# Down projection of a two-FFN encoder layer as a 2x2 block product of seven products (Strassen), added straight into the residual

## What was changed

With the hidden tiles and the model features cut into two halves each, and the tokens into two, the down projection becomes a 2x2 block product: seven products M1 to M7 of 4 output tiles and 11 hidden tiles, in the order M2, M6, M1, M3, M5, M4, M7. Each finished product tile is added, with a factor of +0.5 or -0.5, straight into the one or two blocks of H that it belongs to. The hidden tiles are computed in the order 0, 11, 1, 12, ..., so that a pair (f, f + 11) is there after two; VectorE makes five block sums or differences of each pair, and seven rows of half the tokens go to DRAM in place of the two tiles. The rows of a product are read back, into one of two sets of 11 tiles, while the product two before it ends. The weights of five of the seven products are sums or differences of two blocks: both blocks are loaded and VectorE adds them. A weight unit is three hidden tiles by two output tiles (the last of four is two by two), there are 56 units per FFN in a ring of four, and the ring lies in the memory of the gate and up weights. The second half of the tokens is now the one that is finished first, and the order of the tiles in the norms, in the stores and in the first product after the FFN follows that. The core of the diff:

```diff
-F_GROUPS = ((0, 1, 2, 3), (4, 5, 6, 7), (16, 17, 18, 19), (8, 9, 10, 11), (12, 13, 14, 15), (20, 21))
-F_ORDER = [f for g in F_GROUPS for f in g]
-F_EIGHTS = (tuple(range(0, 8)), tuple(range(8, 16)), tuple(range(16, NF)))
-DOWN_UNITS = [(0, (d, d + 1), g) for d in range(0, KD, 2) for g in F_GROUPS]
-DOWN_UNITS += [(1, (d, d + 1), g) for d in range(0, KD - 2, 2) for g in F_GROUPS]
-DOWN_UNITS += [(1, (d,), g) for d in (KD - 2, KD - 1) for g in F_EIGHTS]
-DOWN_STEPS = [(u, h, d, f) for u, (h, ds, fs) in enumerate(DOWN_UNITS)
...
+PAIRS = NF // 2
+F_GROUPS = ((0, 1, 2), (3, 4, 5), (6, 7, 8), (9, 10))
+F_TILES = (((0, 1), (2, 3), (16, 17), (18, 19), (4, 5), (20, 21), (6, 7), (22, 23), (36, 37), (38, 39), (32, 33)),
+           ((34, 35), (8, 9), (10, 11), (24, 25), (26, 27), (12, 13), (14, 15), (28, 29), (30, 31), (40, 41), (42, 43)))
+DOWN = ("M2", "M6", "M1", "M3", "M5", "M4", "M7")
+DOWN_X = {"M6": 0, "M2": 1, "M3": 2, "M1": 3, "M7": 4, "M4": 5, "M5": 6}
+DOWN_W = {"M1": ((0, 0), 1, (1, 1)), "M2": ((1, 0), 1, (1, 1)), "M3": ((0, 0),), "M4": ((1, 1),),
+          "M5": ((0, 0), 1, (0, 1)), "M6": ((1, 0), -1, (0, 0)), "M7": ((0, 1), -1, (1, 1))}
+DOWN_INTO = {"M1": ((0, 0, 0.5), (1, 1, 0.5)), "M2": ((1, 0, 0.5), (1, 1, -0.5)), "M3": ((0, 1, 0.5), (1, 1, 0.5)),
+             "M4": ((0, 0, 0.5), (1, 0, 0.5)), "M5": ((0, 0, -0.5), (0, 1, 0.5)), "M6": ((1, 1, 0.5),), "M7": ((0, 0, 0.5),)}
+DH = KD // 2
+DOWN_UNITS = [(s, dp, g) for s in range(len(DOWN)) for dp in range(DH // 2) for g in range(len(F_GROUPS))]
+NUNIT = len(DOWN_UNITS)
+DOWN_STEPS = [(u, s, d, f) for u, (s, dp, g) in enumerate(DOWN_UNITS) for d in (2 * dp, 2 * dp + 1) for f in F_GROUPS[g]]
...
+DRING = 4
...
+X_AHEAD = ((0, 1), (2,), (3, 4), (5,), (6, 7), (8,), (9,), (10,))
+K_ORDER = (4, 5, 6, 7, 0, 1, 2, 3)
+T_ORDER = list(range(NCH // 2, NCH)) + list(range(NCH // 2))
+HALF_SUMS = {33: [(0, 0)], 34: [(0, 1)], 35: [(0, 2)], 36: [(0, 3)], 37: [(0, 4)], 38: [(0, 5)], 40: [(0, 6)], 41: [(0, 7)],
+             48: [(1, 0)], 49: [(1, 1)], 50: [(1, 2)], 51: [(1, 3)], 52: [(1, 4)], 53: [(1, 5)]}
+FINAL = {43: ["sums"], 45: [5], 47: [6], 49: [7], 51: [8], 53: [9]}
...
+def ff_tile(n):
+
+    return n // 2 + PAIRS * (n % 2)
...
-        hidden = [nc.dram_tensor(f"hidden{i}", [NF, P, T], F32, kind="Internal").ap() for i in range(2)]
+        hidden = [nc.dram_tensor(f"hidden{i}", [PAIRS, P, 7, HALF], F32, kind="Internal").ap() for i in range(2)]
...
-                for u, (h, ds, fs) in enumerate(DOWN_UNITS):
+                        sp.dma_start(by_k(AR[:, buf, :]), cols(w)[:, :, ff_tile(m) * P:(ff_tile(m) + 1) * P]).then_inc(loaded[b], 16)
+                for u, (s, dp, g) in enumerate(DOWN_UNITS):
+                    b = u % DRING
                     if u == 0:
                         sp.wait_ge(low_left, product_at(i, NF - 2, "P4") + 1)
-                    if u == 1:
+                    if u in (1, 2):
                         sp.wait_ge(low_left, product_at(i, NF - 1, "P4") + 1)
-                    src = w_down[0][fs[0] * P:(fs[-1] + 1) * P, ds[0] * P:(ds[-1] + 1) * P].rearrange("(c p) n -> p c n", p=P)
-                    load(DOWN_SLOTS[u], src, lambda v: v[:, 0:len(fs) * len(ds) * P].rearrange("p (c n) -> p c n", c=len(fs)))
+                    if u in (2, 3):
+                        sp.wait_ge(product_done, product_at(i, NF - 1, ("P3", "P4")[u - 2]) + 1)
+                    if u >= DRING:
+                        sp.wait_ge(step_done, i * NSTEP + UNIT_END[u - DRING])
+                    fs = F_GROUPS[g]
+                    for dst, (half, k) in zip((DA[b], DB[b]), DOWN_W[DOWN[s]][::2]):
+                        src = w_down[0][(PAIRS * k + fs[0]) * P:(PAIRS * k + fs[-1] + 1) * P,
+                                        (DH * half + 2 * dp) * P:(DH * half + 2 * dp + 2) * P]
+                        sp.dma_start(dst[:, 0:len(fs) * 2 * P].rearrange("p (c n) -> p c n", c=len(fs)),
+                                     src.rearrange("(c p) n -> p c n", p=P)).then_inc(down_loaded[b], 16)
...
+            def hidden_back(i, lo, s, f):
                 hw = (T - lo) // 2
-                a = lo + h * hw
-                pool.wait_ge(hidden_out[f % 2], 16 * (i * NF // 2 + f // 2 + 1))
-                pool.dma_start(tile_f(hid_low(f))[:, 0:hw], hidden[i][f][:, a:a + hw]).then_inc(hidden_in[group_of(f)], 16)
+                row = DOWN_X[DOWN[s]]
+                out = first_out if row < 2 else d12_out if row == 2 else pair_out
+                pool.wait_ge(out, 16 * (i * PAIRS + f + 1))
+                pool.dma_start(tile_f(hid_low(s, f))[:, 0:hw], hidden[i][f][:, row, 0:hw]).then_inc(hidden_in[s % 2][group_of(f)], 16)
...
+                for s in range(2, len(DOWN)):
+                    for f in range(PAIRS):
+                        pool.wait_ge(step_done, i * NSTEP + F_END[s - 2, f])
+                        hidden_back(i, lo, s, f)
...
+                def store_first(j):
+                    pool.wait_ge(first_made, i * PAIRS + j + 1)
+                    pool.dma_start(hidden[i][j][:, 0:2, 0:hw], QT[0][:, 0:2, 0:hw]).then_inc(first_out, 16)
+
+                def store_pair(j):
+                    pool.wait_ge(d12_made, i * PAIRS + j + 1)
+                    pool.dma_start(hidden[i][j][:, 2, 0:hw], QT[0][:, 3, 0:hw]).then_inc(d12_out, 16)
+                    pool.wait_ge(pair_made, i * PAIRS + j + 1)
+                    pool.dma_start(hidden[i][j][:, 3:7, 0:hw], QT[1][:, 0:4, 0:hw]).then_inc(pair_out, 16)
...
-                for n, (u, h, d, f) in enumerate(DOWN_STEPS):
-                    at_ = h * KD + d
-                    hd, fs = DOWN_UNITS[u][1:]
-                    begins, ends = n == 0 or DOWN_STEPS[n - 1][0] != u, n + 1 == UNIT_END[u]
-                    slot = DOWN_SLOTS[u]
-                    if begins:
-                        unit(slot)
+                for n, (u, s, d, f) in enumerate(DOWN_STEPS):
+                    at_ = s * DH + d
+                    fs = F_GROUPS[DOWN_UNITS[u][2]]
+                    b = u % DRING
+                    if n == 0 or DOWN_STEPS[n - 1][0] != u:
+                        pe.wait_ge(down_low, i * NUNIT + u + 1)
                         for what in FINAL.get(u, ()) if i else ():
                             if what == "sums":
                                 half_sums(0)
                             else:
                                 leave(what)
-                    first, last = f == DOWN_STEPS_OF[h, d][0], f == DOWN_STEPS_OF[h, d][-1]
+                    first, last = f == 0, f == PAIRS - 1
                     if first:
                         if at_ >= 3:
-                            pe.wait_ge(down_taken, i * 2 * KD + at_ - 2 if at_ < 2 * KD - 1 else i * 2 * KD + at_ - 1)
+                            pe.wait_ge(down_taken, i * NTAKE + at_ - 2 if at_ < NTAKE - 1 else i * NTAKE + at_ - 1)
                         else:
                             pe.wait_ge(chain_taken, taken_at(i, NF - 1, ("s167", "C12", "C21")[at_]) + 1)
                     if d in (0, 1):
-                        pe.wait_ge(hidden_left, (2 * i + h) * NF + F_ORDER.index(f) + 1)
+                        pe.wait_ge(hidden_left, (len(DOWN) * i + s) * PAIRS + f + 1)
                     bank = PAIR[DOWN_BANKS[at_]]
-                    col = (fs.index(f) * len(hd) + hd.index(d)) * P
-                    for wt, x in ((WH, tile_r(hid_high(f))), (WH, tile_r(hid_low(f))), (WL, tile_r(hid_high(f)))):
+                    col = (fs.index(f) * 2 + d % 2) * P
+                    for wt, x in ((DHI[b], tile_r(hid_high(s, f))), (DHI[b], tile_r(hid_low(s, f))),
+                                  (DAR[b], tile_r(hid_high(s, f)))):
                         for q in range(2):
                             opens = first and not seen.get(q)
                             seen[q] = True
-                            mm = nc.tensor.matmul(bank[:, q, 0:qw], wt[:, slot, col:col + P], x[:, q * qw:(q + 1) * qw],
-                                                  start=opens, stop=last and wt is WL)
+                            mm = nc.tensor.matmul(bank[:, q, 0:qw], wt[:, col:col + P], x[:, q * qw:(q + 1) * qw],
+                                                  start=opens, stop=last and wt is DAR[b])
...
+                def down_cast(u):
+                    b = u % DRING
+                    if W_PARTS[u] == 2:
+                        act.wait_ge(down_summed, i * W_SUMS[-1] + W_SUMS[u])
+                    else:
+                        act.wait_ge(down_loaded[b], 16 * (i * W_ALL[b] + W_LOADS[u]))
+                    if u < 2:
+                        act.wait_ge(low_left, product_at(i, NF - 1, ("P2", "P7")[u]) + 1)
+                    n = len(F_GROUPS[DOWN_UNITS[u][2]]) * 2 * P
+                    nc.scalar.activation(DHI[b][:, 0:n], DA[b][:, 0:n], ACT.Copy).then_inc(down_high, 1)
+
+                def hidden_high(s, f):
```

(207 more changed lines are left out.)

267 lines of the change are left out of this document (111 added, 156 removed).

## What the kernel has to compute

```python
def swiglu(x, w_gate, w_up, w_down):
    return (jax.nn.silu(x @ w_gate) * (x @ w_up)) @ w_down

h = h + FFN_RES * swiglu(rmsnorm(h, ffn1_norm), ffn1_w_gate, ffn1_w_up, ffn1_w_down)   # FFN_RES = 0.5
h = h + token_mixing(rmsnorm(h, mix_norm), w_in, ...)
h = h + FFN_RES * swiglu(rmsnorm(h, ffn2_norm), ffn2_w_gate, ffn2_w_up, ffn2_w_down)
y = rmsnorm(h, final_norm)[:, N_META:]
```

## Where the time went without the edit

| | before |
|---|---|
| time, median of 3 runs | 2605.31 us |
| span of the profiled execution | 2602.5 us |
| TensorE (PE) busy, matmuls | 2471.0 us (95%), 15731 |
| weight loads of TensorE (PEld) busy | 2356.8 us (91%) |
| VectorE (DVE) busy | 1632.8 us (63%) |
| ScalarE (ACT) busy | 767.5 us (29%) |
| read from HBM, written | 165.82 MB, 54.05 MB |
| chain that ended last, share of TensorE | 83% |
| in it: gate and up matmuls (L660), down matmuls (L696) | 39%, 23% |

### One profiled run, no edit

The page is one execution under the profiler, slowest core; times in us unless marked ns, Lnnn a source line. Parts: engine busy times, 40 slices in busy tenths (PEclk is TensorE's granted clock), DMA queues, the critical chain, the costliest instruction groups (busy, mean ns, idle before and its releaser), DMA issues.

```text
span 2602.5 us, 37030 instructions
## 1 busy us (share of the span) xinstructions
PE 2471.0 (95%) x15731; PEld 2356.8 (91%) x15731; DVE 1632.8 (63%) x1967; ACT 767.5 (29%) x1022; POOL 129.3 (5%) x233
## 2 busy tenths in 40 slices
PE   6999999999999999998989878979999999999998
PEld 5899999999999987887877757879999999999998
DVE  6866666666142358878788786387666666643522
ACT  6322222223132222333232333152222222331421
POOL 2000000002010000000000000100000000100000
PEclk9999999999999999999999988989999999999999
DMA  6222222218262311101011211302222122453421
GB/s 214 70 67 67 72 72 70 72 46 296 70 191 96 113 46 45 34 27 36 17 43 35 80 63 41 127 21 87 71 70 72 61 80 71 152 189 121 150 100 63
DMA packets 204579, 222.25 MB, mean 85 GB/s; under 512 B 7552, under 2 KB 182336, under 8 KB 204416
## 3 DMA queue, kind: packets, MB, share of 16 engines
q1 hardware_dynamic: 180848, 119.09, 15.0%
q0 software_dynamic: 23568, 100.81, 10.4%
HBM read 165.82 MB, written 54.05 MB: 84 GB/s over the span
## 4 chain that ended last, share of the span: by engine, by line
PE 83%; DVE 10%; ACT 3%; issue 2%; DMA 1%; SPq 0%; DVEq 0%; ACTq 0%
PE PS L660 39%; PE PS L696 23%; PE PS L566 15%; PE PS L744 2%; DVE COUT L2015 1%; DMA WR<-in_ffn_w_down 1%; DMA AR<-in_ffn_w_up 1%; DVE WL L1419 1%; ACT XB L1024 0%; DVE XEF L1580 0%; DVE SC L1954 0%; PE PS L617 0%; ACT FB L1227 0%; PE PS L770 0%; ACT Q L1227 0%
## 5 line engine op out<-in xcount | busy, mean ns | idle before, releaser
L660 PE MATMUL PS<-XB,AW 128*128 128x324 f32 (+1 forms) x5280 | 962.9, 312 | 23.2 <-DVE QT L1662 8.1
L660 PEld LDWEIGHTS PS<-XB,AW 128*128 128x128 f32 x5280 | 830.7, 190 | 24.9 <-issue 19.9
L1419 DVE TENSOR_TENSOR WL<-WR,WH 128x1024 fp32r<-128x1024 f32 (+1 forms) x135 | 153.5, 1138 | 407.8 <-ACT WH L1118 361.2
L696 PE MATMUL PS<-XB,WH 128*128 128x324 f32 (+1 forms) x2048 | 385.7, 310 | 5.4 <-DVE WL L1419 3.7
L696 PEld LDWEIGHTS PS<-XB,WH 128*128 128x128 f32 x2048 | 322.6, 188 | 6.4 <-DVE WL L1419 4.2
L660 PE MATMUL PS<-HR,AW 128*128 128x324 f32 (+1 forms) x1408 | 322.8, 310 | 0.0
L566 PE MATMUL PS<-XH,WH 128*128 128x512 f32 (+2 forms) x864 | 229.4, 374 | 8.6 <-DVE T L2028 6.1
L660 PEld LDWEIGHTS PS<-HR,AW 128*128 128x128 f32 x1408 | 237.5, 189 | 0.0
L696 PE MATMUL PS<-XB,WL 128*128 128x324 f32 (+1 forms) x1024 | 234.1, 310 | 0.0
L1118 ACT ACTIVATE WH<-WR 128x1024 fp32r<-128x1024 f32 (+1 forms) x96 | 94.9, 989 | 423.3 <-PE PS L696 410.9
L566 PE MATMUL PS<-XL,WH 128*128 128x512 f32 (+2 forms) x864 | 219.4, 363 | 0.0
(11 more groups left out here) (276 smaller groups left out, 2775.1 us busy)
## 6 DMA issues: line engine op xcount, KB each, us to landing
WR<-in_ffn_w_down SPq DMA_DIRECT2D x78, 512.0 KB, 3.8
AR<-in_ffn_w_gate SPq DMA_DIRECT2D x44, 512.0 KB, 3.8
AR<-in_ffn_w_up SPq DMA_DIRECT2D x44, 512.0 KB, 3.8
WR<-in_w_in SPq DMA_DIRECT2D x28, 512.0 KB, 3.9
hidden<-QT POOLq DMA_DIRECT2D x22, 648.0 KB, 3.4
hidden<-QT POOLq DMA_DIRECT2D x22, 640.0 KB, 3.5
XBF<-hidden POOLq DMA_DIRECT2D x32, 324.0 KB, 5.2
XBF<-hidden POOLq DMA_DIRECT2D x32, 320.0 KB, 5.0
```

What stands on the lines that cost most here:

```text
L660: mm = nc.tensor.matmul(PAIR[q_ % 3][:, q, 0:qw], w[:, slot, kk * P:(kk + 1) * P], x[:, q * qw:(q + 1) * qw], start=first, stop=kk == KH - ...
L696: mm = nc.tensor.matmul(bank[:, q, 0:qw], wt[:, slot, col:col + P], x[:, q * qw:(q + 1) * qw], start=opens, stop=last and wt is WL)
L1419: tt(WL[:, s, 0:n], WR[:, s, 0:n], WH[:, s, 0:n].bitcast(F32), ALU.subtract).then_inc(split_lo[s], 1)
```

## Expected

TensorE was taken as the limit, at a granted clock of 1.00. From 2605.3 us, 77.8 us of removed matmuls came off and about 4 us of waits were added: 2531.5 us, predicted as 2531, range 2522 to 2553.

## Measured

The edit cost 1.1% of the run time.

The changed kernel takes 2628.61 us (median, 2625.80 to 2631.56) against 2605.19 us for the kernel before in the same comparison: a ratio of 1.0106, 95% interval 1.0091 to 1.0121. It is 23 us slower (0.9 to 1.2%), where 74 us faster was forecast.

What follows compares the result with a forecast made beforehand.

Steps and rivals of the forecast that it cites:

- The matmuls removed: Down projections on TensorE: 264 matmuls less per FFN, at 148.3 and 146.4 ns, 77.8 us saved in all.
- VectorE's added work: Block sums raise VectorE from 0.67 to about 0.75 in gate and up; at most 28 us per 38.7 us down product.
- About 4 us of waits in all: Few waits, at the first units and last additions; loads asked for some 15 us before use, landing in 3.8 us.
- The stated risk: Loads queue behind hidden tiles, in-order VectorE passes delays on; 112 units each 0.8 us late: 90 us, 2617 us; slower 0.06.

## Looking back

### Why the prediction was wrong

**Main cause.** The change loses because VectorE's program puts the weight sum of the unit three ahead in front of the addition of a finished output tile. The sum's load has only just been asked for, VectorE waits for it, and TensorE finds no free PSUM pair. In the changed kernel TensorE waits 32.4 us and 27.9 us for that addition in the two down projections. With the addition put in front of the sum and nothing else changed, these waits are 7.7 and 3.6 us, and the kernel takes 2571.2 us in place of 2628.6; the kernel before takes 2601.8 beside it.

**The matmuls removed: right.** 264 matmuls less per FFN at 148.3 and 146.4 ns were to give 77.8 us. The profile counts 15203 matmuls after and 15731 before, 528 less. With the addition put in front of the sum, and the input tiles of the first three products and the residual asked for in the order of their use, the down projections last 286 and 284 us (601 to 887 and 2229 to 2513), 29 and 32 us less than before, of the 39 each that the matmuls are worth, and the kernel takes 2537.4 us.

**VectorE's added work: right.** It was to rise from 0.67 to 0.75 of the gate and up stretch: measured 193.78 / 260 = 0.745, and TensorE stays full there. In the down projection it was to stay under 28 us in 38.7; it is busy 195 us of 333, which is 27.9 us for each of the seven products. Its load was sized rightly; its place in the program was not.

**"About 4 us of waits in all": the step that failed.** It rested on a load being asked for about 15 us before TensorE uses it. But the first to use it is VectorE, whose sum stands in the same round of its loop as the request, 3.6 or 5.3 us of matmuls (24 or 36 at 148.3 ns), while the second block takes 4.7 us to land (median) and is issued 0.4 us behind the first; and whatever stands behind that sum in VectorE's program waits too. Measured: 42.1 and 37.4 us of waits on TensorE, where the kernel before has 2.6 and 2.8 us. Whether a load asked for one unit sooner would do as well as the new order was not run.

**The clock was left out of the sum.** The granted clock was 1.00 in the down projections before, and 0.93 and 0.94 in the changed kernel. In the first, 333 us less 42 us of waits leave 291 us for 1848 matmuls, which at 148.3 ns take 274: about 17 us lost beside the waits, most of it to the lower clock. Right behind a wait of 8.64 us, four matmuls took 1.45 us in place of 0.75, the level of 1.2 GHz for 2.4, and the 10 us behind it were granted 0.77. The Trainium skill says in "TensorE: Matmul & The Clock Gate", Part 1, that idle time of the array brings it down to 1.2 GHz and sustained work brings it back; the trace agrees.

**The sum, remade.** Both down projections took 18.4 and 14.6 us more than before (first to last matmul: 332.9 for 314.5, 331.1 for 316.5). The matmuls removed were to take 77.8 us off them, so 110.8 us were lost there. The waits are 74.1 us of that (79.5 less the 5.4 of the kernel before), where about 4 were forecast; some 37 us are left. An estimate from the trace puts about 26 of these down to the lower clock: where half the clock was granted, TensorE was busy for 29.5 and 30.1 us with 113 and 116 matmuls, which at 148.3 and 146.4 ns take 16.8 and 17.0 us. What took the other 11 us is not shown. The stretch between the down projection and the second FFN, nearly the same code, was 7.7 us shorter in the changed kernel's trace; over the ten kernels traced here it lies between 774 and 783 us, so that this is no gain that could be put down to the change.

**The stated risk: the right path, a cause that was only part of it.** The prediction gave 2617 us, at a chance of 0.06, for loads that queue behind the hidden tiles, with each of the 112 units starting 0.8 us late because an in-order VectorE passes each delay on. VectorE passing the delay on was right, though it came as 18 waits of up to 8.6 us and not evenly. The queue was not needed for it. With the hidden tiles of five products not read back the kernel took 2610.5 us in one run. From 655 to 900 us the waits for the addition then fell from 20.4 to 10.0 us and did not go, and the second weight block landed after 3.9 us (median, 4.0 with the tiles) and at the latest after 5.9 us (8.8). With all tiles read and the addition put in front of the sum, the block landed after 4.2 us there, at the latest after 8.9, and 6.8 us of the waits were left. So the crowd made the waits longer, and the order let them reach TensorE. In the first 50 us of each down projection the crowd also counts by itself. With the input tiles and the residual asked for in a better order, but the addition still behind the sum, the kernel took 2609.3 us; with the addition in front of it too, 2562.5. There, 390 GB/s from 625 to 650 us still made weights land in 11 to 15 us (measured with the residual spread out further, at 2555.6 us). With the third product's tiles asked for and split later as well, and the last of the residual in pairs, the kernel took 2537.4 us.

### What to carry to other kernels

Count the lead of a prefetch to the first instruction that waits for it, on whichever engine, and then read on in that engine's program: everything behind that instruction inherits the wait, and what frees a buffer of the bottleneck belongs in front of it. Here VectorE, busy for 0.59 of the stretch, held up TensorE, and its order alone was worth 57 us. Where a change multiplies transfers, look at the first stretch of the stage, in which everything is asked for at once, and not at the mean, and price a stall of TensorE with the lower clock behind it, about a third more here (some 26 us behind 79.5, an estimate from the trace).

### What was not expected of the hardware

Most of a wait's cost can be had back without moving a byte less: the same 289 MB pass in 2537 us and in 2629 us. Where the transfers filled the DMA engines' time (390 GB/s from 625 to 650 us, with the residual spread out), the loads did not land slightly later but three to four times later than where the share was 0.55 (183 GB/s from 655 to 900 us of the changed kernel): 10.6 and 15.2 us in the median for the first and second block of 384 KB, three loads each, against 3.1 and 4.0.
